# Compact 64- and 32-wide array tiles in the RWKV solve and chunk chain, and an earlier load of the output weights

**Profile.** One profiled execution on the slowest core, in us unless ns is written; L12 is line 12 of the kernel. 1 busy time (PEld: TensorE's weight loads), 2 busy tenths in 40 slices (PEclk: granted clock), 3 DMA queues, 4 the chain that ended last, 5 costly groups with the idle time before them and its releaser, 6 DMA issues. The chain is left out here.

```text
span 1461.2 us, 24801 instructions
## 1 busy us (share of the span) xinstructions
PE 1343.9 (92%) x8954; PEld 1176.4 (81%) x8954; DVE 1068.6 (73%) x1962; ACT 525.4 (36%) x884; POOL 233.8 (16%) x194
## 2 busy tenths in 40 slices
PE   6999865898879699999997899999999999999997
PEld 5988642687634599999997899999997888888885
DVE  4566699544453378998987688888885555699998
ACT  4432123332011344434342233333324444544444
POOL 1020222001010000000004000000007740055552
PEclk9999776999989799999998999999999999999998
DMA  6431110000041433545453343344336665599997
GB/s 229 135 115 58 65 74 2 1 1 30 3 195 36 144 116 103 166 143 179 140 161 113 110 133 126 123 129 129 122 122 227 198 189 197 191 372 383 381 389 267
DMA packets 62348, 219.17 MB, mean 150 GB/s; under 512 B 9168, under 2 KB 9728, under 8 KB 61248
## 3 DMA queue, kind: packets, MB, share of 16 engines
q1 hardware_dynamic: 48608, 180.30, 36.6%
q0 software_dynamic: 11360, 33.64, 6.2%
q10 hardware_dynamic: 2304, 4.20, 0.8%
HBM read 207.64 MB, written 10.42 MB: 149 GB/s over the span
## 5 line engine op out<-in xcount | busy, mean ns | idle before, releaser
L1521 ACT ACTIVATE hi<-raw 128x1024 fp32r<-128x1024 f32 x272 | 288.5, 1061 | 563.5 <-PE ph L1648 379.6
L1525 DVE TENSOR_TENSOR lo<-raw,hi 128x1024 fp32r<-128x1024 f32 x272 | 338.2, 1269 | 159.2 <-ACT hi L1521 149.2
L1644 PE MATMUL ph<-xh,hi 128*128 128x320 f32 x1152 | 349.7, 317 | 7.3 <-ACT hi L1521 7.3
L1645 PE MATMUL ph<-xl,hi 128*128 128x320 f32 x1152 | 342.3, 311 | 0.0
L1644 PEld LDWEIGHTS ph<-xh,hi 128*128 128x128 f32 x1152 | 218.7, 190 | 10.4 <-ACT hi L1521 7.6
L1645 PEld LDWEIGHTS ph<-xl,hi 128*128 128x128 f32 x1152 | 218.7, 190 | 0.0
L1648 PE MATMUL ph<-xh,lo 128*128 128x320 f32 x1152 | 194.4, 311 | 10.0 <-DVE lo L1525 10.0
L1648 PEld LDWEIGHTS ph<-xh,lo 128*128 128x128 f32 x1152 | 176.0, 189 | 11.6 <-DVE lo L1525 11.6
L1904 POOL DMA_INDIRECT vg<-in_v,idx_v x64 | 94.6, 1478 | 459.7 <-POOLq L1527 301.8
L2005 PE MATMUL acc<-hi,xh 128*128 128x512 f32 x512 | 137.8, 391 | 3.0 <-ACT hi L1521 3.0
L2005 PE MATMUL acc<-hi,xl 128*128 128x512 f32 x512 | 137.3, 390 | 0.0
(11 more groups left out here) (368 smaller groups left out, 1761.3 us busy)
## 6 DMA issues: line engine op xcount, KB each, us to landing
raw<-in_uT SPq DMA_DIRECT2D x128, 512.0 KB, 3.4
raw<-in_v SPq DMA_DIRECT2D x128, 512.0 KB, 4.1
wraw<-in_w_in SPq DMA_DIRECT2D x30, 512.0 KB, 3.5
raw<-in_w_q SPq DMA_DIRECT2D x16, 512.0 KB, 3.5
wo<-in_w_out SPq DMA_DIRECT2D x4, 1024.0 KB, 10.8
hs_scratch<-hs ACTq DMA_DIRECT2D x16, 256.0 KB, 2.0
sth<-in_state_h SPq DMA_DIRECT2D x1, 2048.0 KB, 7.9
out_hgrn_s<-stn SPq DMA_DIRECT2D x1, 2048.0 KB, 7.0
```

Of the source, the lines that this page charges most:

```text
L1521: act.activation(wide(hi[slot]), wide(raw[r]), ACT.Copy).then_inc(t_hi, 1)
L1525: dve.tensor_tensor(wide(lo[slot]), wide(raw[r]), wide(hi[slot]), ALU.subtract).then_inc(t_lo, 1)
L1644: pe.matmul(o, hi[slot][:, c], xh[:, c], start=c == 0, stop=False)
L1645: pe.matmul(o, hi[slot][:, c], xl[:, c], start=False, stop=False)
```

**Starting point.**

| what | value |
|---|---|
| median of 3 runs | 1467.54 us (1462.4 to 1470.45) |
| profiled execution | 1463.06 us, span 1461.2 us |
| mean granted TensorE clock | 0.957 |
| PE, DVE, ACT, POOL busy in the span | 1343.9, 1068.6, 525.4, 233.8 us |

**Task.**

```python
def step(s, inp):                       # s: (B, H, N_value, N_key)
    rt, wt, kt, vt, kkt, at = inp
    sa = jnp.einsum('bhvk,bhk->bhv', s, -kkt)
    s = (s * wt[:, :, None, :] + sa[..., None] * (kkt * at)[:, :, None, :]
         + vt[..., None] * kt[:, :, None, :])
    return s, jnp.einsum('bhvk,bhk->bhv', s, rt)
...
ob = (yn + bonus).reshape(bsz, seq, HB_WIDTH) * g
out = jnp.concatenate([oa, ob], axis=-1).astype(h.dtype) @ w_out
```

**Modification.** The diagonal blocks are stored and multiplied by themselves. A prompt tile's matrices become [128, 8 heads x 64]: rows 0 to 63 hold the first chunk's 64x64 block of each head, rows 64 to 127 the second's. The tail's become [96, 8 x 32], three 32x32 blocks. Each step issues, head by head, one matmul per block, so that two array tiles (rows 0-63 to columns 0-63, and rows 64-127 to columns 64-127), or three of 32x32, take turns; one PSUM bank then holds all 8 heads. Score matmuls contract over the 64 features of one head, so `AR` keeps two variants in place of four and needs no zeros; `bk` keeps three tiles in place of five padded slots. Masks are kept as 64- and 32-wide patterns (`c64`, `c32`) in `misc`.

The solve's order is written out by hand: tiles 0 and 1 alternate step by step, and the tail's scores and steps are put between them. In the chain, X and Y from values are issued for all four chunks ahead of the first, the state's part from `vr` is issued before U, samples read X and Y in one 16-column product per head, and the tail's X comes back through a product with the identity. The sample states `ss` and the output weights `wo` are loaded by SP at the start of the solve.

```diff
-        ARx = y_mem.sb("ARx", [P, 4, 4, C])
+        AR = y_mem.sb("AR", [P, 4, 2, C])
...
-        bk = y_mem.sb("bk", [P, 2, 5, 512])
+        bk = y_mem.sb("bk", [P, 2, 3, 512])
...
-                pool.memset(ARx[64:128, :, 0::2], 0.0).then_inc(zeroed, 1)
-                pool.wait_ge(zeroed, 3)
-                pool.memset(ARx[0:64, :, 1::2], 0.0).then_inc(zeroed, 1)
-                pool.wait_ge(zeroed, 4)
-                pool.memset(bk[:], 0.0).then_inc(zeroed, 1)
-                pool.memset(vr[:], 0.0).then_inc(zeroed, 1)
+                pool.wait_ge(zeroed, 2)
...
-                for g in range(2):
-                    half = slice(64 * g, 64 * g + 64)
-                    if g:
-                        pool.wait_ge(rt_made, 1)
-                    pool.tensor_tensor(ARx[half, :, 2 + g], zm[half, 0:4], pinc[half], ALU.mult).then_inc(rt_made, 1)
+                pool.tensor_tensor(AR[:, :, 1], zm[:, 0:4], pinc[:], ALU.mult)
...
-                    if i == 2:
-                        ins = act.activation(bk[0:96, what - 1, 4], src[0:96], ACT.Copy)
-                    else:
-                        act.activation(bk[0:64, what - 1, 2 * i], src[0:64], ACT.Copy)
-                        ins = act.activation(bk[64:128, what - 1, 2 * i + 1], src[64:128], ACT.Copy)
-                    ins.then_inc(tok_free, 1)
+                    act.activation(bk[0:TW[i], what - 1, i], psl[0:TW[i], 4 + n % 2, :], ACT.Copy).then_inc(tok_free, 1)
...
+        blocks = [[(64 * b, 64, 128 * i + 64 * b) for b in range(2)] for i in range(2)] + \
+                 [[(32 * b, 32, 256 + 32 * b) for b in range(3)]]
+        step_bank = [2, 6, 0]
...
+            @block.sync
+            def _(sp):
+                sp.dma_start(ss[:], inp["state_r"]).then_inc(states_in, 16)
+                for g in range(4):
+                    sp.dma_start(wo[:, 2 * g:2 * g + 2], inp["w_out"][:, 2 * g:2 * g + 2]).then_inc(w_in_slot[g], 16)
...
+                def scores(name, i, lhs):
+                    for j in range(4):
+                        for g in range(2):
+                            half = slice(64 * g, 64 * g + 64)
+                            for p0, w, c0 in blocks[i]:
+                                ins = pe.matmul(pb6[p0:p0 + w, bank_at[name] + g, 2 * w * j:2 * w * j + 2 * w],
+                                                lhs[half, j, c0:c0 + w], AR[half, j, :, c0:c0 + w], start=True, stop=True)
+                    ins.then_inc(sc_full, 1)
...
+                def step(i, name):
+                    n, lhs, rhs, dst, who = steps[i][name]
+                    names_ = list(steps[i])
...
+                    if n >= 2:
+                        pe.wait_ge(*taken(i, names_[n - 2]))
+                    for r in reads[name]:
+                        pe.wait_ge(*taken(i, r))
...
+                    for h in range(HB):
+                        for p0, w, _ in blocks[i]:
+                            b = slice(p0, p0 + w)
+                            ins = pe.matmul(pb6[b, step_bank[i] + n % 2, w * h:w * h + w], lhs[b, h],
+                                            ident[b, b] if rhs is None else rhs[b, h], start=True, stop=True)
+                    ins.then_inc(mm_full[i], 1)
+
+                lower("low0", 0)
+                scores("u0", 0, Bt)
+                lower("low1", 1)
+                scores("u1", 1, Bt)
+                for i in range(2):
+                    step(i, "N2")
+                    step(i, "N2t")
+                for i in range(2):
+                    step(i, "R1")
+                    step(i, "N4")
+                pe.wait_ge(sc_free, free_at["u0"])
+                scores("k0", 0, Kt)
+                pe.wait_ge(sc_free, free_at["u1"])
+                scores("k1", 1, Kt)
+                for i in range(2):
+                    step(i, "N4t")
+                    step(i, "R2")
...
+                for i in range(2):
+                    step(i, "R3")
+                step(2, "N2")
+                step(2, "N2t")
+                for i in range(2):
+                    step(i, "R")
...
```

The chain of the changed kernel, cut to PE's order for one chunk and to the tail's last products:

```diff
+                for c in range(4):
+                    i, ts, r = c // 2, slice(64 * c, 64 * c + 64), rows(c)
                     if c:
                         pe.wait_ge(st_done, c)
                         pe.wait_ge(x_ready, c)
+                        for h in range(HB):
+                            j, g = divmod(h, 2)
+                            half = slice(64 * g, 64 * g + 64)
+                            ins = pe.matmul(Xc[r, g, i, j], AR[half, j, 0, ts], st[half, (c - 1) % 2, j],
+                                            start=False, stop=True, skip_group_check=True)
+                        ins.then_inc(x_full, 1)
...
+                        pe.matmul(Sc[64 * g:64 * g + 64, j], bk[r, 1, i, hv(h)], vr[r, i, hv(h)], start=h < 2, stop=False,
...
+                    if c in (1, 2):
+                        sample_reads(2 * c - 2)
+                        sample_reads(2 * c - 1)
                     pe.wait_ge(x_ready, c + 1)
...
+                        ins = pe.matmul(U[r, hv(h)], TT[i][r, h], xb[r, hv(h)], start=True, stop=True)
                     ins.then_inc(u_full, 1)
...
+                        ins = pe.matmul(Sc[64 * g:64 * g + 64, j], bk[r, 0, i, hv(h)], ub[r, hv(h)], start=False, stop=True,
+                                        skip_group_check=True)
                     ins.then_inc(st_full, 1)
...
+                for k in range(2):
+                    for h in range(HB):
+                        j, g = divmod(h, 2)
+                        half = slice(64 * g, 64 * g + 64)
+                        for b in (1, 2):
+                            r = slice(32 * b, 32 * b + 32)
+                            ins = pe.matmul(new_s[b - 1][half, j], bk[r, k, 2, hv(h)],
+                                            uv[r, k, h].rearrange("p s v -> p (s v)"), start=k == 0 and j % 2 == 0,
+                                            stop=k == 1, skip_group_check=True)
...
+                dve.tensor_tensor(uv[0:96, 0], ub[0:96].rearrange("p (h v) -> p h v", h=HB).unsqueeze(2)
+                                  .to_broadcast([96, HB, 4, HN]),
```

More of the change, by code:

```diff
@@ L898, in _ @@
                 dve.wait_ge(tok_src, 2)
[L899 to L903, removed]
+                dve.scalar_tensor_tensor(out=AR[:, :, 0], in0=At[:], scalar=-1.0, in1=kkn[:], op0=ALU.mult, op1=ALU.mult)
                 link(dve.tensor_tensor(Kt[:], k7[:], Bt[:], ALU.mult))
@@ L940, in build_program @@
+        steps = [solve_steps(i) for i in range(3)]
         reads = {"N2": [], "N2t": [], "R1": ["N2"], "N4": ["N2", "N2t"], "N4t": ["N2", "N2t"], "R2": ["N4", "R1"],
@@ L942, in build_program @@
                  "F2": ["F", "Ft"], "Z2": ["F2", "Z1"]}
[L943 to L950, removed]
-        with nc.Block() as block:
+        nth = lambda i, name: sum(1 for o in steps[i].values() if o[0] <= steps[i][name][0] and o[4] == steps[i][name][4])
@@ L952, in _ @@
+        taken = lambda i, name: ((by_act if steps[i][name][4] == "a" else by_dve)[i], nth(i, name))
+        with nc.Block() as block:
+            @block.sync
[3 more added lines that the diff above has]
+                    sp.dma_start(wo[:, 2 * g:2 * g + 2], inp["w_out"][:, 2 * g:2 * g + 2]).then_inc(w_in_slot[g], 16)
             @block.tensor
             def _(pe):
[L954 to L989, removed]
-                            else:
-                                ins = pe.matmul(pb6[0:w, n % 8, m, 0:w], pick(lhs), pick(rhs), start=True, stop=True)
-                        ins.then_inc(mm_full, 1)
@@ new lines, in lower @@
+                def lower(name, i):
+                    for j in range(4):
+                        for g in range(2):
+                            half = slice(64 * g, 64 * g + 64)
+                            for p0, w, c0 in blocks[i]:
+                                ins = pe.matmul(pb6[p0:p0 + w, bank_at[name] + g, w * j:w * j + w],
+                                                AR[half, j, 0, c0:c0 + w], Bt[half, j, c0:c0 + w], start=True, stop=True)
+                    ins.then_inc(sc_full, 1)
@@ new lines, in _ @@
+                step(2, "N2")
+                step(2, "N2t")
+                for i in range(2):
+                    step(i, "R")
+                step(2, "R1")
+                step(2, "N4")
+                for i in range(2):
+                    step(i, "F")
+                    step(i, "Ft")
+                step(2, "N4t")
+                step(2, "R2")
+                for i in range(2):
+                    step(i, "Z1")
+                    step(i, "F2")
+                step(2, "N8")
@@ new lines, in _ @@
+                for i in range(2):
+                    lower(f"low{i}", i)
+                    upper(f"u{i}", i)
+                for i in range(2):
+                    rest(f"u{i}", i)
+                add(0, "R1")
+                add(1, "R1")
+                keys("k0", 0)
+                keys("k1", 1)
```

(51 more changed lines are left out.)

453 lines of the change are left out of this document (240 added, 213 removed).

**Estimate beforehand.** PE's matmuls were taken to bound the solve, a ring of short dependent pieces the chain. Savings 7 + 43 + 21 + 1.7 = 72.7 from 1463.1 us give 1390.4, forecast as 1395 for the runs' median; range 1381 to 1433, own range 1381 to 1407.

**Effect.** The kernel now needs 3.7% less time.

The changed kernel takes 1409.62 us (median of four runs, 1407.07 to 1414.34) where the kernel before took 1464.97 in the runs beside it: a ratio of 0.9625, 95% interval 0.9593 to 0.9657. The forecast was 1395: the direction and the range hold, but the time lies 14.6 us above it, beyond the forecast's own range, which ends at 1407. The gain is 55.4 us where 72.7 were forecast. The profiled execution took 1407.29 us, with a span of 1405.5.

What follows compares the result with a forecast made beforehand.

Steps and rivals of the forecast that it cites:

- The solve, 43 less: Solve's block: 1616 pairs at 0.029 us with overlapping tiles, plus 3 us, make 50 us against 93.0.
- a rival at 18 us: Solve: instruction supply slows beside the weight transfer, about five fetches doubled, 18 us more, 1413 in all; chance 0.06.
- The rule on banks: Solve's full steps: row tiles writing one PSUM bank would serialise by the skill's rule, 1424 instead of 1395; serialising rival's chance 0.13.
- The chain, 21 less: Chain's block: 44 us against 65.4, with chunks of 5.0 us instead of 8.50; bounds 17 to 25.
- the ring: Chain, per chunk: dependent X, copy, U, ACT copy, state product, add and six hand-overs, 5.0 us in all.
- in PE's gaps: Chain: other reads (Y, samples) sit in PE's idle gaps, adding nothing to the 5.0 us chunk.
- the clock as a rival: Clock falls to 1.2 GHz: full steps 26 us more, 128-column scores 3, chain about 10, 1434 in all; chance 0.09.
- The block ahead, 7 less: Block ahead of the solve: fewer memsets, POOL instructions and copies, and a halved L902, save 5.0 to 8.7 us, taken as 7.
- the bound of 8.7: Block ahead of the solve: the better end of its forecast saving, 5.0 to 8.7 us.
- its free case: Block ahead of the solve: DVE's L877 and L880 both pass before POOL's product starts, 7 us less; otherwise 3.3.
- The weights, 1.7 less: Output block: weight loads moved to the solve's SP queue remove PE's 1.7 us wait at L1303.
- What they lose in length the span loses: Solve and chain: nothing else runs beside these blocks, so their shortening passes to the span.

Runs made afterwards that it cites:

- the small-tile kernel: Changed kernel plus three unused products of 256 columns in the chain's first chunk, on one 32x32 tile instead of the whole array: 1405.42 us.
- the serial one: Changed kernel with the solve's loop over blocks put outside the loop over heads, so array tiles no longer alternate: 1445.83 us (one execution).

**Why the prediction was right in direction and 17 us of the gain were missing.**

*The solve, 43 less.* Measured 43.1. Tiles in overlap, the pace of instruction supply, no wait for ACT or DVE: all as forecast. That the number fits so closely is in part luck. PE was busy 40.2 us, not 46.9, and idle for issue where 3 us were allowed for a slow start and the close; the fetches slowed beside the weights, a rival at 18 us, cost some 4.6 by the means above; and 50.0 is the shortest of seven profiles with the loads in the solve.

*The rule on banks.* The steps write both row tiles into one bank and run at 0.030 us a pair, 0.051 one after the other. The Trainium skill, TensorEngine Tiling (Array Packing), "Restrictions and Gotchas", keeps different row tiles from one bank at the same time; for tiles that differ in row and in column, so on other partitions, no run here shows a cost of it.

*The chain, 21 less.* This step failed, in one term: the clock. At full clock a chunk takes 4.97 us, where 5.0 was worked out, and the block 43.0 to 45.5 where the clock held for at least 23 us (48.0 with sixteen extra products), where 44 was. The 5.0 is in part luck: the ring alone takes 4.58, and the sample reads, put at nothing as sitting "in PE's gaps", add 0.4. The prediction carried the 1.00 of the old chunk over to the new one, and gave the clock as a rival only with "PE is never idle there", a reason given for the solve alone; it isn't so there either (idle 9.8 of 50.0 us), and in five other profiles the solve's clock did fall for a while. Its own figure for the chain at half clock, about 10 more, is what happened: 55.4. The Trainium skill, TensorE: Matmul & The Clock Gate, "Part 1: The HAM clock gate", has the clock follow how busy PE has been; here PE was busy 26.8 of 26.8 us and the clock stayed at half, so busy time as the profile counts it doesn't decide alone. Why the fall comes at 7 us into the chain in some executions and, with the chain's code unchanged, at 23 to 33 us in others is not settled. Of the kernels without full products in the first chunk, those without the weight loads in the solve lost it early in 5 of 12 executions, those with them in 11 of 13 (the small-tile kernel and the serial one left out); no run shows how the one leads to the other.

*The block ahead, 7 less.* Measured 9.2, above the bound of 8.7. The mechanism held, in its free case: L877 and L880 passed ahead of POOL's product, 0.42 and 0.32 us for 3.40 and 3.29, 6.0 less. The scalings beside the memsets, left under "should also end sooner" without a price, shrank by 8.3 us (4.4 of it from 6.22 to 1.81), but DVE then waits for ACT, so the operation behind that wait, the second row here, comes only 1.3 us earlier in the block. L902 gave 1.6, and the end of the block some 0.8. POOL's product now meets other scalings, 4.13 us for the 1.23 of the third row; only 0.5 of that shows, because DVE had waited there for PE before.

```profile
210.23 6.22 DVE L858 TENSOR_SCALAR kkn<-zm,feat 128x352 f32<-128x352 f32 x4 [0.30 <-PEq L578]
...
223.25 0.89 DVE L866 TENSOR_SCALAR Lw<-Lw 128x1408 f32<-128x1408 f32 x1
...
239.49 1.23 DVE L885 TENSOR_SCALAR k<-aT,feat 128x352 f32<-128x352 f32 x4
```

*The weights, 1.7 less.* The wait is gone and the output block 3.1 shorter, but a part, by the means all, of that was paid in the solve.

*"What they lose in length the span loses."* This sentence failed. A list that gets shorter moves every loop behind it, and the loop of the expert block fell badly: 5.4 us. The Trainium skill, Runtime: NRT & Kernel Launch, "Instruction fetch mechanics", says that a taken branch whose target has left the small window of fetched pages waits for a fetch. The trace agrees: 5 packets a turn and 3 us, against none.

The terms against the forecast: 2.2, 0.1 and 1.4 more, 11.1 and 5.4 less, and 4.2 less in the first and last stretch, which no edit touched: 17.0 short of 72.7, which leaves 55.7; the two profiled executions lie 55.8 apart.

**What to carry to other kernels.**

When matmuls are cut into small tiles, ask of every stage, not only of the largest, whether the clock still holds there: read the granted clock by stage; three unused full products in the right gap were worth some 10 us here. After any change in the length of an engine's list, compare the loops behind it: a stall for issue at the loop's turn and packets of kind instruction in every turn show a bad place, and tiny instructions in an idle gap (88 here) mended it. Before a load is moved to a stage where the DMA rings are idle, see whether that stage lives on instruction supply.

**What was not expected of the hardware.**

- A PE that was busy 14.00 of 14.00 us on one tile at a time, mostly 64x64, dropped to 1.2 GHz and stayed there for 26.00 us of full work; in the changed kernel's solve two tiles in alternation held 2.4 GHz through gaps of 1.79 and 2.27 us. In five other profiles of that solve the mean granted clock was 0.94 to 0.97.
- Three products of 128x128 by 256 (0.70 us each) kept the clock in four of four executions, the same columns on a 32x32 tile (0.61 us each) in two of six. Sixteen such full products, and three with the weight loads moved to the chain, kept it in four of four and six of six.
- The same DVE loop of 70 us a turn runs without a fetch or with 5 packets of 8 KB and a stall of 2.8 to 3.1 us a turn, by where it starts.
